# Eight-core trunk inference: order and queues of the first x and weight loads, and the time of the second tile's x load

### Which function is being tuned?

```python
D_MODEL = 1024
BATCH = 8
SEQ = 2048
DEPTH = 2
DEC_BATCH = 128
DEC_SEQ = 4
D_FF = 2816

def rmsnorm(x, g):
    xf = x.astype(jnp.float32)
    y = xf * lax.rsqrt(jnp.mean(xf * xf, axis=-1, keepdims=True) + EPS)
    return (y * g.astype(jnp.float32)).astype(x.dtype)

def swiglu(h, w_up, w_down):
    gate, up = jnp.split(h @ w_up, 2, axis=-1)
    return (jax.nn.silu(gate) * up) @ w_down

def trunk_layer(x, p, conv_buf, pool_buf, start, w):
    h = rmsnorm(x, w['g_ffn1'])
    x = x + 0.5 * swiglu(h, w['w_ffn1_up'], w['w_ffn1_down'])
    h = rmsnorm(x, w['g_mix'])
    z = h @ w['w_in']
...
    x = x + merged @ w['w_o']
    h = rmsnorm(x, w['g_ffn2'])
    x = x + 0.5 * swiglu(h, w['w_ffn2_up'], w['w_ffn2_down'])
    h = rmsnorm(x, w['g_ple'])
    x = x + jax.nn.sigmoid(h @ w['w_ple_gate']) * (p @ w['w_ple_proj'])
    return x, v_a, new_conv, new_pool
```

### What does the change do?

At the begin GpSimd holds weight unit 0 back until slice 3 of the first group's x is there, and unit 1 until slice 7; unit 2 has no wait of its own any more, but follows in the same queue. The even slices of the first group are issued by SyncE, the odd ones by ScalarE, with events of their own (`x_first1`, 3, 5, 7; the list of events grows by these). Tile 1's group 0 is loaded once the first down product of tile 0 is done, instead of once the last square of the first norm is done.

```diff
@@ -630,6 +630,9 @@
 
         def xcols(t, g):
             return slice(MG[t][g][2], MG[t][g][2] + MG[t][g][1])
+
+        def x_event(c, t, g):
+            return f"x_first{c}" if (t, g) == (0, 0) and c % 2 else f"x_in{c}_{g % 2}"
 
         def squares_at(nk):
             t, l, nm, g = nk
@@ -811,14 +814,17 @@
             b_free = {0: ("consts", 0), 1: ("consts", 0)}
             for it in order:
                 kind, key = it[0], it[1]
-                if kind == "square":
+                if kind == "xin" and key == (0, 0):
+                    for c in range(1, 8, 2):
+                        act.dma_start(out=xT[:, c, xcols(0, 0)], in_=x_d[:, c * MG[0][0][1]:(c + 1) * MG[0][0][1]]).then_inc(sig(x_event(c, 0, 0), (0, 0), 16), 16)
+                elif kind == "square":
                     t, l, nm, g = key
                     if (t, g) == (1, 0):
                         act.wait_ge(*at("down", (0, L - 1, 1, 7, 1)))
                     elif t == 1:
                         act.wait_ge(*at("pg", (0, L - 1, 7, 1)))
                     c = it[2]
-                    act.wait_ge(*at(f"x_in{c}_{g % 2}", (t, g)))
+                    act.wait_ge(*at(x_event(c, t, g), (t, g)))
                     act.activation(out=squares_at(key)[:, c, :], in_=xT[:, c, xcols(t, g)], func=AF.Square).then_inc(sig("square", (key, c)), 1)
                 elif kind == "rstd":
                     t, l, nm, g = key
@@ -1146,8 +1152,8 @@
                     l, name, parts = P.units[key]
                     size = unit_size(parts)
                     src = w_d[unit_start[key]:unit_start[key] + 128 * size].rearrange("(p e) -> p e", p=128)
-                    if key == 2:
-                        pool.wait_ge(*at("x_in7_0", (0, 0)))
+                    if key < 2:
+                        pool.wait_ge(*at(x_event(3 + 4 * key, 0, 0), (0, 0)))
                     pool.dma_start(out=ring[:, P.offset[key]:P.offset[key] + size], in_=src).then_inc(sig(f"w{key % NLAND}", key, 16), 16)
                 elif kind == "constants":
                     pool.dma_start(out=wsT_b[:].rearrange("p g t -> p (g t)"), in_=wsT_d).then_inc(sig("cb_in", 0, 16), 16)
@@ -1195,14 +1201,14 @@
                 if kind == "xin":
                     t, g = key
                     if key == (1, 0):
-                        sp.wait_ge(*at("square", ((0, 0, "f0", 0), 7)))
+                        sp.wait_ge(*at("down", (0, 0, 0, 0, 0)))
                     for c in range(8):
                         if t == 1 and g > 0:
                             y_chunk(0, g - 1, c)
                             if c > 1:
                                 sp.wait_ge(*at(f"y_out{c - 2}", (0, g - 1, c - 2)))
                                 x_chunk(t, g, c - 2)
-                        else:
+                        elif key != (0, 0) or c % 2 == 0:
                             x_chunk(t, g, c)
                             if key == (0, 0) and c == 0:
                                 sp.dma_start(out=vec_sb[:], in_=vecs).then_inc(sig("vec_in", 0, 16), 16)
```

More of the change, by code:

```diff
@@ L528 @@
           "tap0", "ybin", "chist", "xc", "xccopy", "phead", "plev", "pfix", "pooled", "phist", "pc", "pcs", "sg", "sgb", "sgmul", "gate", "ybr",
-          "gsig", "mprod", "msum", "merged", "wo", "st_in", "small_out", "v_out") + tuple(f"y_out{c}" for c in range(8)) + tuple(f"x_in{c}_{q}" for c in range(8) for q in range(2)) + tuple(f"w{i}" for i in range(NLAND))
+          "gsig", "mprod", "msum", "merged", "wo", "st_in", "small_out", "v_out") + tuple(f"y_out{c}" for c in range(8)) + tuple(f"x_in{c}_{q}" for c in range(8) for q in range(2)) + tuple(f"x_first{c}" for c in range(1, 8, 2)) + tuple(f"w{i}" for i in range(NLAND))
 def build_nc():
```

### What did one profiled run look like?

How to read it: one execution, slowest core, us unless ns; L and a number is a source line. 1 busy time by engine, 2 the same in 40 slices (tenths; PEclk the granted TensorE clock), 3 DMA queues, 4 the chain that set the end, 5 groups by cost and what they waited for, 6 DMA issues and landing times.

```text
span 3237.3 us, 48119 instructions; the slowest of 8 cores (3230.3 to 3237.3 us)
## 1 busy us (share of the span) xinstructions
PE 3106.8 (96%) x17152; PEld 1676.4 (52%) x17152; DVE 1272.1 (39%) x2320; ACT 935.4 (29%) x1737; POOL 200.9 (6%) x405
## 2 busy tenths in 40 slices
PE   7999999999999999999799989999999998999997
PEld 3444444444444444444466546666656654666664
DVE  2225643226123744225322384522352237543226
ACT  3115323114114323114311432321151133223114
POOL 1000000000000000000000000000000000000000
PEclk9999999999999999999899999999999999999999
DMA  8544345434542354442643433544435423344431
GB/s 179 83 75 78 54 80 90 75 69 72 88 76 53 73 89 84 82 80 44 137 84 71 74 57 60 86 70 71 70 60 86 74 46 68 64 81 72 76 69 56
DMA packets 69349, 247.29 MB, mean 76 GB/s; under 512 B 10048, under 2 KB 18304, under 8 KB 66560
## 3 DMA queue, kind: packets, MB, share of 16 engines
q0 software_dynamic: 51888, 222.98, 40.7%
q1 hardware_dynamic: 17232, 21.24, 2.2%
HBM read 457.04 MB, written 10.10 MB: 144 GB/s over the span
## 4 chain that ended last, share of the span: by engine, by line
PE 85%; DVE 8%; issue 3%; ACT 2%; DMA 1%; DVEq 0%; POOL 0%; SPq 0%; ACTq 0%; POOLq 0%
PE bank L101 85%; DVE sb_lev L107 2%; DVE sb_hT L110 2%; DVE sb_tmpB L110 1%; DMA y<-sb_xT 1%; ACT L104 1%; DVE sb_tmpA L107 1%; DVE sb_xT L110 1%; DMA sb_xT<-x 0%; ACT sb_hT L104 0%; DVE sb_R L107 0%; ACT sb_rstd L104 0%; DVEq L98 0%; DVE sb_xT L107 0%; ACT sb_tmpA L104 0%
## 5 line engine op out<-in xcount | busy, mean ns | idle before, releaser
L101 PE MATMUL bank<-sb_hT,sb_ring 128*128 128x512 bf16 (+2 forms) x11200 | 2090.6, 344 | 56.5 <-DVE sb_R L107 34.6
L101 PEld LDWEIGHTS bank<-sb_hT,sb_ring 128*128 128x128 bf16 x11200 | 1098.0, 98 | 982.0 <-issue 92.7
L101 PE MATMUL bank<-sb_R,sb_ring 128*128 128x512 bf16 (+2 forms) x5120 | 968.6, 342 | 1.9 <-DVE sb_R L107 1.9
L104 ACT ACTIVATE sb_tmpA<-bank 128x512 f32<-128x512 f32 (+2 forms) x800 | 416.9, 522 | 1361.8 <-PE bank L101 1354.3
L101 PEld LDWEIGHTS bank<-sb_R,sb_ring 128*128 128x128 bf16 x5120 | 500.4, 98 | 415.0 <-issue 3.8
L107 DVE TENSOR_TENSOR sb_R<-sb_tmpA,bank 128x512 bf16<-128x512 f32 (+2 forms) x440 | 261.4, 594 | 983.4 <-PE bank L101 907.1
L125 POOL DMA_DIRECT2D sb_ring<-weights x352 | 187.1, 537 | 2895.0 <-PE bank L101 2819.1
L104 ACT ACTIVATE sb_hT<-sb_xT 128x512 bf16<-128x512 f32 (+2 forms) x252 | 138.5, 556 | 543.9 <-DVE sb_xT L110 442.5
L107 DVE TENSOR_TENSOR sb_tmpA<-sb_tmpA,bank 128x512 f32<-128x512 f32 (+2 forms) x240 | 142.3, 593 | 231.0 <-PE bank L101 153.8
L110 DVE SCALAR_TENSOR_TENSOR sb_xT<-bank,sb_xT 128x320 f32<-128x320 f32 (+2 forms) x160 | 95.6, 597 | 302.4 <-PE bank L101 302.4
L110 DVE SCALAR_TENSOR_TENSOR sb_hT<-sb_xT,sb_vec_sb,sb_rstd 128x512 bf16<-128x512 f32 (+2 forms) x320 | 189.2, 654 | 49.0 <-ACT sb_rstd L104 49.0
(11 more groups left out here) (81 smaller groups left out, 708.0 us busy)
## 6 DMA issues: line engine op xcount, KB each, us to landing
sb_ring<-weights POOLq DMA_DIRECT2D x220, 512.0 KB, 6.3
sb_ring<-weights POOLq DMA_DIRECT2D x64, 704.0 KB, 6.8
sb_ring<-weights POOLq DMA_DIRECT2D x48, 768.0 KB, 9.0
sb_ring<-weights POOLq DMA_DIRECT2D x20, 1024.0 KB, 9.5
sb_xT<-x SPq DMA_DIRECT2D x16, 256.0 KB, 12.6
y<-sb_xT SPq DMA_DIRECT2D x16, 256.0 KB, 4.3
sb_xT<-x SPq DMA_DIRECT2D x16, 192.0 KB, 22.3
y<-sb_xT SPq DMA_DIRECT2D x16, 192.0 KB, 1.9
```

Of the source, the lines that this page charges most:

```text
L101: return QUIET if self.e is None else self.e.matmul(*a, **k)
L104: return QUIET if self.e is None else self.e.activation(**k)
```

### How long did it take before?

| | before |
|---|---|
| time, median of 3 runs | 3540.85 us |
| lowest and highest of them | 3239.76 and 3695.08 us |
| the profiled execution's own time | 3238.92 us |
| its span | 3237.3 us |
| spans of its 8 cores | 3230.3 to 3237.3 us |
| TensorE busy in the span | 3106.8 us, 96% |
| VectorE, ScalarE, GpSimd busy | 39%, 29%, 6% |
| chain that ended last | 85% TensorE, 8% VectorE, 3% issue, 2% ScalarE, 1% DMA |
| granted TensorE clock, slowest core | 0.988 |
| HBM read, written | 457.04 MB, 10.10 MB |

### What did the forecast say?

The prediction took TensorE, 96% busy, to bound the kernel. From 3238.9 us it took 7.5 us for the earlier x and added 2 us of weight waits, giving about 3233 us, range 3224 to 3245.

### What happened to the run time?

The edit hardly moved the run time (+0.18%).

| | before | changed |
|---|---|---|
| time, median of 22 runs | 3237.97 us | 3243.84 us |
| ratio, with 95% interval | | 1.0018 (1.0011 to 1.0026) |
| the profiled execution, its span | 3238.92, 3237.3 us | 3243.34, 3241.8 us |
| first up product starts, median of the 8 cores | 23.15 us | 18.8 us |
| second up unit starts, median (range) | 34.9 us (34.4 to 35.1) | 38.1 us (37.0 to 40.8) |

The change costs 0.18%, some 6 us. In some executions of either kernel the cores of one die run at a lower clock and the time is longer; the ratios, and the median times of the experiments, leave these out, and the median of the first three runs ahead of the change, 3540.85 us, held two of them. "Second up unit" is the start of the products that follow the sums of group 1's squares; "first down result" is VectorE's first residual update, the end of a stretch where both kernels have the same work.

What follows compares the result with a forecast made beforehand.

Steps and rivals of the forecast that it cites:

- Group 0's last slice at about 11 us instead of 18.8: Start of the kernel: with x loading alone from about 2 us, the first group's last slice lands 7 to 8 us earlier.
- 7 to 8 us earlier for the first product: Start of the kernel: the first product, at 22.72 us before, moves with the last slice, 3.9 us behind it.
- neither length changes; the change moves only their start: Last slice to first product stays 3.9 us, and from there to TensorE's unbroken stretch at 34.22 us another 11.5 us.
- The sum for 26 us: Opening loads: by mean queue rates all end at about 26 us, where the second unit would be wanted at about 27.
- 1 to 3 us of new waits for weights: First weight units: unit 0 follows slice 3, unit 1 slice 7, giving back 1 to 3 us of the gain.
- My strongest way to the other side: Gated units land late behind the second group's x; TensorE starves some 4 us for each of four; about 3248 us.
- the change acts only in the first 34 us: Claim that the change can act only ahead of 34 us, after which the chain of waits is TensorE alone.
- The late load of tile 1's x is harmless: Load of the next tile's x: moved later, it is still far ahead of its use.
- The 5.5 us of transfer: Early x loads: loading the next tile's x later frees 1.5 MB, 5.5 us of transfer, early.
- Within 2%: Whole kernel: chance 0.96 that the time stays within 2%, with 0.02 each for faster and slower by over 2%.

### Why was the prediction wrong?

The kernel took 3243.84 us instead of 3237.97, 5.9 us more, where 6 us less was forecast. The main cause: the change starts eight weight units at about 12 us, seven of them 7 us earlier than before, while over a third of the x that the first norms need (some 1.6 of 4.2 MB on the slowest core) is still on its way. x and weights then share the DMA engines packet by packet, x falls from 320 to 68 GB/s, and the last slice of group 1, the second group of x, is squared only at 35.9 to 39.7 us. TensorE must sum these squares before it goes on to the products of the second up unit. With one wait added, which holds the third weight unit and all behind it until group 1's x has landed, the second up unit started at 29.0 instead of 38.1 us (34.9 before), and the kernel took 3232.9 us instead of 3243.3 (3238.25 before, 0.9966 of it with an interval of 0.9938 to 0.9995, 0.9983 by the medians). That flips the sign of the change.

Point by point:

- **Group 0's last slice at about 11 us instead of 18.8, 7 to 8 us earlier: nearly right.** The gate that waits for it opened at 11.5 to 13.3 us; that is 7.2 us earlier than before in the median over the cores.
- **Of that, 7 to 8 us earlier for the first product: too large.** It came 4.3 us earlier (18.8 instead of 23.15 us, medians over the cores). The length behind the last slice, 3.9 us, did not stay. On the slowest core VectorE began to scale the slices 3.6 us after the gate opened instead of 2.6, as four squares had to be taken in one block. The product then started 2.7 us later instead of 0.9: unit 0, held for slice 3, was not there, and TensorE's last wait was for the weights.
- **From the last slice to the first product, and from there to the unbroken stretch of TensorE, "neither length changes; the change moves only their start": this is the step that failed.** The second length is the one that decides. From the first product to the second up unit it was 11.7 us before (23.15 to 34.9) and 19.3 us after (18.8 to 38.1). The length had been fixed by computation only because group 1's x was complete by then (its eight squares ran without a wait at 29.8 us, and by 24 us, when the third unit's data began to move, the queue of x had moved 4.43 MB, more than both groups hold); the change took that condition away. The sum for 26 us (both groups of x, two units and the biases) comes near for a kernel in which these go first: with the later units held, the gate behind group 1's x opened at 24.7 to 27.1 us, with the biases still to come. But in the changed kernel the third unit's own wait is gone, and seven more units are in the queue right behind the second. I read the order of issue as an order of service. The profile before already showed otherwise: at 24 to 30 us its queues for x and weights took 185 and 177 packets, turn by turn.
- **1 to 3 us of new waits for weights: the wrong stream.** The first four units were named as those that might starve; behind unit 0 the weights came in time and x did not. My strongest way to the other side had TensorE waiting for weights and x served first, the opposite of what happened; that it had the right sign, and 3248 us not far from 3243.84, was luck.
- **TensorE's clock was left out.** That the change acts only in the first 34 us missed it too. TensorE waited for the late slices, and when it resumed it was granted 0.50 (1.2 GHz) for some us: on the slowest core 18 products took 6.94 us, 386 ns each against 219 later. From the second up unit to the first use of the folded biases, VectorE's next common mark, the cores took 50.4 to 52.0 us instead of 49.2. The first down result (VectorE's first residual update) is 5.25 us late; 3.2 of that are the later start and about 2 the lower clock. With the later units held for group 1's x the clock stayed at 1.00 on all cores from 20 to 50 us.
- **The second queue brings nothing by itself: not said, and so.** With the waits of the weight units as before, two queues gave the first product at 23.45 us instead of 23.15 and 3237.8 us. The Trainium skill, "DMA: Bandwidth & Descriptors", section "Rules for kernel authors", says that spreading DMAs over issuing engines doesn't help bandwidth, only saves issue time; this run agrees. With the waits on x it did harm: put back to one queue, the changed kernel took 3241.2 us instead of 3243.3 and its first down result came 2 us earlier.
- **The late load of tile 1's x is harmless: right,** as to its later use. Alone it gave 3237.9 us and a first down result at 190.5 us, as before. The 5.5 us of transfer that the prediction counted as freed were behind group 1's x in their queue; in this run they bought nothing.
- **Within 2%: right.** The range reached up to 3245 us and held the median of 3243.84 by its width alone: the change of +5.9 us went the other way from the 6 us forecast.

### What carries over to other kernels?

Before a wait is moved to an earlier event, list every transfer that it holds back, and what else is still in flight when it opens: here the gate on the third unit had been protecting group 1's x without being written for it. Across queues, order of issue is no order of service; when two streams run together, give each the rate that the trace shows for it in a window where both are busy, not its share over a long one. Don't take a mean rate for the arrival of one slice, which may come later than that (6 us later here). Count a long wait of TensorE dearer than its length, as it may come back at the lower clock (about 2 us on top of 3.2 here). If one stream is needed first, hold the other until it has landed, and put the gate behind the last load that the next compute needs, not behind the first group of it.

### What was not expected of the hardware?

- The sharing is lopsided. Beside the weights x kept 68 of 320 GB/s: its packets are 1.9 KB and take some 0.10 us of an engine, against 3.7 KB and 0.33 us for those of the casting weight loads. The weight queue loses little: 0.69 MB in 5 us beside x (changed kernel, 19 to 24 us), and alone, with the later units held for group 1's x, 0.70 MB from 30 to 35 us and 0.75 MB from 35 to 40 us, the two rows here.

```profile
q0 software_dynamic: 188, 0.70, 106.8%
...
q0 software_dynamic: 209, 0.75, 97.7%
```

  So one us in which weights run earlier takes some 0.25 MB from x and costs it, at 68 GB/s, over 3 us: an estimate from the two rates.
- A slice can land later than the mean rate of its queue says. On core 4 of the changed kernel the queues of x had moved 4.25 MB by 33 us, the size of both groups and the norm vectors, but the last slice was squared at 39.08 us.
- The late slices spread the cores. The second up unit started within 0.6 us on all eight before and within 3.8 us after; the time is that of the slowest, and the two cores that start last (40.2 and 40.8 us) also have the longest spans, 3241.8 and 3239.9 us.
